# SSD scan of a streaming encoder: the gated output of the preceding group is made behind the second half's weights on VectorE

### What does this kernel compute?

```python
def step(s, blk):                     # one block of tokens
    xq, aq, bq, cq = blk
    acum = jnp.cumsum(aq, axis=1)
    decay = jnp.exp(jnp.where(mask, acum[:, :, None] - acum[:, None], -jnp.inf))
    w = jnp.einsum('btgn,bsgn->btsg', cq, bq)[..., None] * decay
    y = jnp.einsum('btsgh,bsghp->btghp', w, xq)
    y = y + jnp.exp(acum)[..., None] * jnp.einsum('btgn,bghpn->btghp', cq, s)
    tail = jnp.exp(acum[:, -1:] - acum)
    s_new = s * jnp.exp(acum[:, -1])[..., None, None] + jnp.einsum('bsghp,bsgn->bghpn', xq * tail[..., None], bq)
    return s_new, y
...
y = y + xs * ssd_d
y = y.reshape(bsz, length, SSD_INNER) * silu(z)      # the gated output
y_a = _group_rmsnorm(y, SSD_GROUPS, ssd_norm)        # needs the sum of its squares
```

### What does the change do?

The call of `dve_y` for the preceding group moves from the end of step "a" to step "b", behind the product for the second half's weights and ahead of the carried part. The same eight groups are made there; the last two have their own step as before. No operation is added or removed.

```diff
             self.dve_weights(dve, i, g, 0)
             if gi and gi - 1 < 2 * self.LAST:
                 self.dve_state(dve, gi - 1)
-                self.dve_y(dve, gi - 1)
         elif kind == "b":
             _, i, g = step
             self.dve_weights(dve, i, g, 1)
+            if 1 <= 2 * i + g <= 2 * self.LAST:
+                self.dve_y(dve, 2 * i + g - 1)
             if i < self.LAST:
                 dve.wait_ge(E("inter_ps"), 2 * i + g + 1)
                 self.dve_carried(dve, 2 * i + g, 4)
```

### Where does the old version spend its time?

One profiled execution on the slowest core, in us unless ns is written; L12 is line 12 of the kernel. 1 busy time (PEld: TensorE's weight loads), 2 busy tenths in 40 slices (PEclk: granted clock), 3 DMA queues, 4 the chain that ended last, 5 costly groups with the idle time before them and its releaser, 6 DMA issues.

```text
span 1681.5 us, 31332 instructions
## 1 busy us (share of the span) xinstructions
PE 1637.9 (97%) x12363; PEld 1494.9 (89%) x12363; DVE 1013.1 (60%) x1877; ACT 646.5 (38%) x1306; POOL 87.4 (5%) x160
## 2 busy tenths in 40 slices
PE   5999999999999999999999999999999999999997
PEld 4879888779899987899998999999999999999995
DVE  3746368664555654445534444565667888888886
ACT  5433345523533332324344343232443333433342
POOL 0000000000222320000000000000000000000001
PEclk8999999999999999999999999999999999999998
DMA  9862445676534437935458755445332323233224
GB/s 349 297 240 68 146 152 169 208 221 207 170 128 146 134 133 233 284 121 179 148 168 279 237 197 177 161 134 157 92 111 61 90 76 95 82 92 85 76 76 163
DMA packets 240684, 266.53 MB, mean 159 GB/s; under 512 B 15711, under 2 KB 213891, under 8 KB 238492
## 3 DMA queue, kind: packets, MB, share of 16 engines
q1 hardware_dynamic: 216474, 235.49, 44.2%
q10 hardware_dynamic: 24066, 29.06, 5.0%
HBM read 203.12 MB, written 61.22 MB: 157 GB/s over the span
## 4 chain that ended last, share of the span: by engine, by line
PE 55%; issue 30%; DVE 4%; PEld 3%; DMA 3%; DVEq 1%; SPq 1%; ACT 1%; POOLq 1%; POOL 0%; ACTq 0%; PEldq 0%
PE pj_acc L478 11%; PE pj_acc L480 10%; PE pj_acc L479 10%; PE pj_acc L492 4%; PE pj_acc L494 4%; PE pj_acc L493 4%; DMA out<-gl_s_in 1%; PEld pj_acc L480 1%; PEld pj_acc L478 1%; PEld pj_acc L479 1%; DVE pj_lo L397 1%; PE mx L2564 1%; PE mx L2509 1%; PE mx L2518 1%; PE mx L2790 1%
## 5 line engine op out<-in xcount | busy, mean ns | idle before, releaser
L478 PE MATMUL pj_acc<-pj_act_hi,pj_lo 128*128 128x320 f32 x1176 | 381.4, 324 | 2.2 <-issue 1.1
L480 PE MATMUL pj_acc<-pj_act_hi,pj_hi 128*128 128x320 f32 x1176 | 363.4, 309 | 0.0
L479 PE MATMUL pj_acc<-pj_act_lo,pj_hi 128*128 128x320 f32 x1176 | 363.2, 309 | 0.0
L478 PEld LDWEIGHTS pj_acc<-pj_act_hi,pj_lo 128*128 128x128 f32 x1176 | 220.8, 188 | 26.0 <-issue 21.2
L479 PEld LDWEIGHTS pj_acc<-pj_act_lo,pj_hi 128*128 128x128 f32 x1176 | 221.0, 188 | 3.9 <-issue 3.3
L480 PEld LDWEIGHTS pj_acc<-pj_act_hi,pj_hi 128*128 128x128 f32 x1176 | 220.7, 188 | 0.0
L397 DVE TENSOR_TENSOR pj_lo<-pj_raw,pj_hi 128x1024 fp32r<-128x1024 f32 (+1 forms) x136 | 168.9, 1247 | 78.5 <-ACT pj_hi L388 74.2
L492 PE MATMUL pj_acc<-pj_lo,pj_act_hi 128*128 128x256 f32 (+1 forms) x560 | 190.6, 340 | 1.2 <-DVE pj_tm_out L612 0.4
L494 PE MATMUL pj_acc<-pj_hi,pj_act_hi 128*128 128x256 f32 (+1 forms) x560 | 184.7, 330 | 0.0
L493 PE MATMUL pj_acc<-pj_hi,pj_act_lo 128*128 128x256 f32 (+1 forms) x560 | 184.7, 330 | 0.0
L388 ACT ACTIVATE pj_hi<-pj_raw 128x1024 fp32r<-128x1024 f32 (+1 forms) x136 | 141.3, 1049 | 44.2 <-PE pj_acc L480 34.5
(11 more groups left out here) (448 smaller groups left out, 3119.9 us busy)
## 6 DMA issues: line engine op xcount, KB each, us to landing
pj_raw<-in_w_in SPq DMA_DIRECT2D x50, 1024.0 KB, 5.9
ar_w<-in_w_ada SPq DMA_DIRECT2D x16, 1024.0 KB, 7.4
pj_raw<-in_w_ffn_gate SPq DMA_DIRECT2D x22, 512.0 KB, 4.0
pj_raw<-in_w_ffn_up SPq DMA_DIRECT2D x22, 512.0 KB, 5.4
pj_raw<-in_w_ffn_down SPq DMA_DIRECT2D x11, 1024.0 KB, 5.0
hd_w<-in_w_ada SPq DMA_DIRECT2D x16, 512.0 KB, 11.5
pm<-pj_tm_out ACTq DMA_DIRECT2D x30, 256.0 KB, 2.0
pt<-pj_cm_out ACTq DMA_DIRECT2D x48, 160.0 KB, 2.1
```

Of the source, the lines that this page charges most:

```text
L478: nc.tensor.matmul(out, lo[:, k, col], ahi[:, k, tok], start=(k == 0), stop=False)
L479: nc.tensor.matmul(out, hi[:, k, col], alo[:, k, tok], start=False, stop=False)
L480: last = nc.tensor.matmul(out, hi[:, k, col], ahi[:, k, tok], start=False, stop=(k == KT - 1))
```

### How long did it take before?

| | before |
|---|---|
| median of 3 runs | 1683.6 us |
| profiled execution | 1683.46 us, span 1681.5 us |
| mean granted clock of TensorE | 0.992 |
| PE busy | 1637.9 us (97%) |
| VectorE busy | 1013.1 us (60%) |
| ScalarE busy | 646.5 us (38%) |

### Did it help?

Run time stayed within half a per cent, up by 0.19%.

| | before | after |
|---|---|---|
| median of 9 runs | 1684.25 us | 1687.91 us |
| range of the runs | 1682.03 to 1687.46 | 1685.24 to 1691.34 |
| ratio after to before | | 1.0019, 95% interval 1.0011 to 1.0028 |
| profiled execution, its span | 1683.46, 1681.5 us | 1691.34, 1689.2 us |
| VectorE busy, ScalarE busy | 1013.1, 646.5 us | 1013.5, 646.5 us |

The kernel is slower by 3.2 us by the ratio (0.0019 x 1684.25), with an interval of 1.9 to 4.7 us; the medians differ by 3.7 us. The profiled execution after the change happens to be the slowest of the nine, so its span must not be set against the span before; stretches of the two traces can be.

The account below looks back on a forecast made before the run. The prediction took TensorE to bound the kernel. A stall of 1.3 us per token tile, 4 x 1.3, gave 5.2 us, a little returned at the last tile; it forecast 1688.4 us, between 1684.2 and 1691.0.

Parts of the forecast that it names:

- TensorE bounds the stretch: SSD stretch: TensorE runs matmul behind matmul, waiting for VectorE only 2.3 us for decay weights and 1.0 us for state.
- ScalarE's square is held behind the exponentials: ScalarE, second half's exponentials: the square of the gated output starts at about 265.9 instead of 263.58, holding the queue.
- The next step's first VectorE operation: VectorE, behind the second remainder: starts at about 269.0 instead of 267.74, so first weights and state follow 1.3 us late.
- Four times 1.3: TensorE's stall for weights and state, once per token tile: 4 x 1.3 gives 5.2 us.
- a little given back: Last token tile: second weights come earlier there, returning a little of the 5.2 us.
- the held ScalarE queue: ScalarE: late square delays rounding to 266.7 instead of 264.39; VectorE's remainder cannot start before 267.8.
- The strongest way to the other side: VectorE's slack and the other projection unit's buffer absorb late rounding, weight waits go: 1682 us; faster by over 0.2%: 0.12.
- slower by over 0.2%: Whole kernel's time: chance 0.65, against 0.23 for within 0.2% and 0.12 for faster by over 0.2%.

### Why was the prediction right, and where it was off?

The main cause of the outcome: before the change VectorE made the gated output while ScalarE was still computing the second half's exponentials. Behind the second half's weights it comes after those exponentials, so work that had filled a wait (1.00 us of VectorE idle time there now, none before) lengthens what follows it, and ScalarE's square of the gated output is held up by 2.34 us. TensorE, the bound, then waits for the next first half's weights and the state: 8.1 us in the SSD stretch instead of 3.3, and the stretch takes 114.87 us instead of 110.08.

- *TensorE bounds the stretch and has little to win from earlier second-half weights.* Right. It waited only 3.3 us for VectorE there before, and the longest single wait, 1.8 us, was for a first half's weights, which didn't get shorter (2.4 us after).
- *ScalarE's square is held behind the exponentials, by about 2.3 us.* Right: the trace after the change shows the square waiting 2.34 us, with the rounding of the next weight block behind it in the queue.
- *The next step's first VectorE operation, which had no idle time before it, comes 1.3 us late, and TensorE stalls for that long.* Right for the second and third tile: the group starts slip by 1.33 and 1.34 us. The stall is shared: 0.74 us for the first half's weights, then 0.81 us for the state.
- *Four times 1.3, or 5.2 us, with a little given back: 4.8 us in the forecast.* Right in sum, partly by luck, and off in its terms. The tiles cost 1.67, 1.33, 1.34 and 0.43 us, 4.8 us in all. The first had been sized too small. The fourth had been sized too large: there VectorE waits only 0.29 us for the exponentials, and at the end 0.2 us come back. The two errors cancel most of each other. That only four of the eight moves cost anything was counted in without a reason; it holds, as the last-but-one point shows.
- *What the prediction didn't see: two chains leave the exponentials and end almost together.* It blamed the held ScalarE queue for the whole delay. VectorE's own chain (exponentials, 1.00 us of idle time before the weights, gated output, carried part, normalisation) ends only 0.38 us before ScalarE's in the second to fourth tile (1.17 us in the first). With the square taken one step later, so that ScalarE was free again, 2.8 of the 4.8 us of added waiting stayed. With ScalarE held for 2 us and VectorE's order as before, 4.2 us of waiting came. With all eight moves kept, the kernel took the time of before only when both were shortened (the square later, and the normalisation put into VectorE's idle time): 0.9998 of it, interval 0.9989 to 1.0008, and 4.1 us of waits. So either chain is enough by itself for more than half of the added waiting, and freeing one leaves what the other makes.
- *The strongest way to the other side, that VectorE's slack absorbs the delay.* It does, in four of the eight steps. With the move made only in the first group's steps, behind which VectorE idled 2.1 to 2.5 us before, TensorE's waits stayed at 3.3 us and the time at 0.9999 of before.
- *The time.* 1688.4 us were forecast and 1687.91 measured. That they lie so close is partly luck: the forecast added 4.8 us to 1683.6, the median of three runs, while nine runs gave 1684.25 and the change cost 3.2 us by the ratio, a third less than forecast. The chance of 0.65 went to "slower by over 0.2%"; the measured 0.19%, with an interval of 0.11 to 0.28%, lies on that boundary.

What stays open: the traces lose 4.8 us in the stretch and the timed runs 3.2 us, whose interval ends at 4.7 us. No later stretch gives time back: from 382.3 us before and 390.1 us after to the end both traces take 1299.2 and 1299.1 us. Executions of one kernel differ by up to 6 us, more than this difference, and no run was made to settle it. In the four other kernels the timed change agrees with the added waiting within its interval: +2.5 us timed and +2.8 waited with the square one step later, +4.2 and +4.2 with ScalarE held, -0.2 and 0.0 with half of the moves, -0.3 and +0.8 with both chains shortened. The 7.7 us between the two profiled spans are 0.5 us ahead of the SSD stretch, 4.8 us in it and 2.5 us in the per-stream state part behind it. In that part, after the change, TensorE waited for two transfers, 0.36 and 1.92 us, instead of one, 1.50 us, and the granted clock fell to 0.50 behind the longer wait. None of the other five traces has that fall, but one trace of the changed kernel doesn't tell whether it belongs to the change.

### What carries over to other kernels?

Before moving an operation behind another one, look at what the engine did while the other's input was being made: an operation that fills an idle gap is free there and can cost much of its length elsewhere (here 1.33 of 1.57 us per tile). Follow from the new place every queue that waits on it, and look for a second chain that ends close behind the first, so that freeing one brings back only the difference (here 0.25 us of 1.33 in the second tile). Then look, step by step, whether the step behind has idle time of its own; here the same move was free in half of its places.

### What did the runs show of the hardware that was not expected?

A wait of TensorE of about 2 us was followed by half its clock in some executions and not in others. Behind a wait of 1.80 us at the last tile the granted clock stayed at 1.00 in the kernel before and fell to 0.50 in the kernel with half of the moves. Behind 2.18 us it fell in the kernel with the squares one step later. Behind 1.79 us (both chains shortened), 2.43 us (the changed kernel) and 2.83 us (ScalarE held alone) it stayed at 1.00. So the length of this wait does not decide it, and what does stays open. With a fall that step took 9.59 or 9.60 us between two group starts, without one 8.00 to 8.22, so a fall cost 1.4 to 1.6 us. The changed kernel's trace shows one more behind the transfer of the states, from its table of stretches:

```profile
372.00:374.00 2.00, 1.39 (x9) 1.39 (x10) 0.00 (x0) 0.60 (x1) 0.00 (x0) 0.77 0.85 244
374.00:376.00 2.00, 2.00 (x10) 2.00 (x9) 0.00 (x0) 1.28 (x3) 0.00 (x0) 0.50 0.04 12
376.00:378.00 2.00, 2.00 (x9) 1.55 (x9) 0.00 (x0) 0.52 (x1) 0.00 (x0) 0.88 0.00 0
```

The Trainium skill, page "TensorE: Matmul & The Clock Gate", section "HAM oscillation — how this bites in real kernels", tells of matmuls that start at half clock behind a wait for a transfer. This trace agrees, with 0.50 from 374 to 376 us behind a wait of 1.92 us. One trace of a stretch can thus be over a microsecond longer than another of the same work, so TensorE's waits are the safer measure of such a change.
